# Caches, convolution weights and small parameters laid out partition-first by the host, one transfer each way

## The edit

The host now hands over and takes back the small arrays with the partition (channel modulo 128) as the outermost axis, and each becomes a single DMA of one contiguous run on each partition. Eight small inputs (`ln_pre`, `gnw`, `caw`, `cqw`, `a_log`, `dt_bias`; the last two repeated on all partitions) are one array `prm` of 128 x 77. `w_ab` is a separate array; before, it was cut out of `w_in`. `prm` is the first DMA that SP issues; `lnpost` has a semaphore of its own, that only stage `yn` waits for, and is issued last of the small ones. The short convolution's cache no longer goes to and from `ua` by DMA, but through new tiles `ha_s` (sample) and `ha` (prompt, two), which GpSimd copies; the store of it is issued at `uh` (slot 38b+40) and waits for the copy, and the waits of GpSimd and VectorE on `d_ta` ahead of block 1 and 17 are gone. New on GpSimd are a wait for the cache's arrival ahead of its loop, and four copies in all.

```diff
-        add(x0 + 2 * SLOTS - 2, 8, "ta", b)
...
-    cca = din("cca", [n_sseq, 2, 512])
-    ccq = din("ccq", [n_sseq, 3, 1536])
+    cca = din("cca", [128, 4, n_sseq, 2])
+    ccq = din("ccq", [128, 12, n_sseq, 3])
...
+    prm_d = din("prm", [128, P_TOT])
...
-    o_cap = dout("o_cap", [n_pseq, 2, 512])
-    o_cqp = dout("o_cqp", [n_pseq, 3, 1536])
+    o_cap = dout("o_cap", [n_pseq, 128, 4, 2])
+    o_cqp = dout("o_cqp", [n_pseq, 128, 12, 3])
...
+        ha = [sb("ha%d" % i, [128, 4, 2]) for i in range(2)]
+        ha_s = sb("ha_s", [128, 4, 4, 2])
...
+            e.dma_start(out=prm[:], in_=prm_d).then_inc(s["d_small"], 16)
             for st, i, x in order:
...
                     if i == 2:
-                        for dst, src in small:
-                            e.dma_start(out=dst, in_=src, allow_slow_non_contiguous=True).then_inc(s["d_small"], 16)
...
-                        for q in range(4):
-                            for k in range(3):
-                                e.dma_start(out=hist_s[:, :, q, k], in_=ccq[q, k].rearrange("(c p) -> p c", p=128),
...
-                            for k in range(2):
-                                e.dma_start(out=uv[:, :, q, k], in_=cca[q, k].rearrange("(c p) -> p c", p=128),
...
+                        e.dma_start(out=wab[:], in_=w_ab).then_inc(s["d_ab"], 16)
+                        e.dma_start(out=hist_s[:], in_=ccq).then_inc(s["d_cq"], 16)
+                        e.dma_start(out=ha_s[:], in_=cca).then_inc(s["d_ca"], 16)
+                        e.dma_start(out=lnpost_bc[:], in_=ln_post.partition_broadcast(128)).then_inc(s["d_lnpost"], 16)
                 elif st == "tq" and (b == 0 or ends(b)):
                     w.wait_ge(s["hout"], 6 * b + 6)
...
+                    if b == 0:
+                        e.dma_start(out=o_cqs, in_=hist_s[:]).then_inc(s["d_tq"], 16)
+                    else:
+                        e.dma_start(out=o_cqp[seq_of(b)], in_=hist_p[seq_of(b) % 2][:]).then_inc(s["d_tq"], 16)
+                elif st == "uh" and (b == 0 or ends(b)):
+                    w.wait_ge(s["ha"], 2 if b == 0 else seq_of(b) + 3)
+                    if b == 0:
+                        e.dma_start(out=o_cas, in_=ha_s[:]).then_inc(s["d_ta"], 16)
+                    else:
+                        e.dma_start(out=o_cap[seq_of(b)], in_=ha[seq_of(b) % 2][:]).then_inc(s["d_ta"], 16)
...
@@ gpsimd, ahead of its loop
-            w.wait_ge(s["d_small"], 16 * 12)
+            w.wait_ge(s["d_small"], 16)
             w.wait_ge(s["d_cst"], 16)
+            w.wait_ge(s["d_ca"], 16)
+            uv, _ = segs(0, ua, 2, 4)
+            e.tensor_copy(out=uv[:, :, :, 0:2], in_=ha_s[:]).then_inc(s["ha"], 1)
...
@@ gpsimd, stage uh
-                    if starts(b + 1):
-                        if b == 0:
-                            w.wait_ge(s["d_ta"], 128)
-                        e.memset(uv[:, :, 0, 0:2], 0.0).then_inc(s["uh"], 1)
...
+                    if b == 0:
+                        w.wait_ge(s["ha"], 1)
+                        e.tensor_copy(out=ha_s[:], in_=uv[:, :, :, ln:ln + 2]).then_inc(s["ha"], 1)
+                    elif ends(b):
...
+                        e.tensor_copy(out=ha[n % 2][:], in_=uv[:, :, 0, ln:ln + 2]).then_inc(s["ha"], 1)
+                    if b + 1 < NB:
+                        uv, ln = segs(1, ua, 2, 4)
+                        if starts(b + 1):
+                            w.wait_ge(s["ha"], 2 + seq_of(b + 1))
+                            e.memset(uv[:, :, 0, 0:2], 0.0).then_inc(s["uh"], 1)
```

More of the change, by code:

```diff
@@ L24 @@
 C_TOT = 1284
+P_LN, P_GN, P_CA, P_CQ, P_AL, P_DT = 0, 8, 9, 21, 69, 73
+P_TOT = 77
 def make_consts():
@@ L439, in _ @@
             w = Once(e)
-            small = [(lnpre_t[:], ln_pre.rearrange("(k p) -> p k", p=128)),
-                     (gnw_t[:], gnw_d.rearrange("(p o) -> p o", o=1)),
-                     (lnpost_bc[:], ln_post.partition_broadcast(128)),
-                     (dtb_bc[:], dt_bias.partition_broadcast(128)),
-                     (negA_bc[:], a_log.partition_broadcast(128))]
-            small += [(caw_t[:, :, j], caw[j].rearrange("(c p) -> p c", p=128)) for j in range(3)]
-            small += [(cqw_t[:, :, j], cqw[j].rearrange("(c p) -> p c", p=128)) for j in range(4)]
+            e.dma_start(out=prm[:], in_=prm_d).then_inc(s["d_small"], 16)
             for st, i, x in order:
@@ L473, in _ @@
+                        e.dma_start(out=hist_s[:], in_=ccq).then_inc(s["d_cq"], 16)
+                        e.dma_start(out=ha_s[:], in_=cca).then_inc(s["d_ca"], 16)
+                        e.dma_start(out=lnpost_bc[:], in_=ln_post.partition_broadcast(128)).then_inc(s["d_lnpost"], 16)
                 elif st == "tq" and (b == 0 or ends(b)):
                     w.wait_ge(s["hout"], 6 * b + 6)
-                    for q in range(4 if b == 0 else 1):
-                        dst = o_cqs[q] if b == 0 else o_cqp[seq_of(b)]
-                        for k in range(3):
-                            e.dma_start(out=dst[k].rearrange("(c p) -> p c", p=128), in_=hist(b)[:, :, q, k],
-                                        allow_slow_non_contiguous=True).then_inc(s["d_tq"], 16)
-                elif st == "ta" and (b == 0 or ends(b)):
-                    uv, ln = segs(b, ua, 2, 4)
-                    w.wait_ge(s["ua"], 2 * b + 2)
-                    for q in range(4 if b == 0 else 1):
-                        dst = o_cas[q] if b == 0 else o_cap[seq_of(b)]
-                        for k in range(2):
-                            e.dma_start(out=dst[k].rearrange("(c p) -> p c", p=128), in_=uv[:, :, q, ln + k],
-                                        allow_slow_non_contiguous=True).then_inc(s["d_ta"], 16)
@@ L899, in _ @@
                     w.wait_ge(s["ca"], 2 * b + x + 1)
-                    if b == 0:
-                        w.wait_ge(s["d_ca"], 128)
-                    else:
-                        w.wait_ge(s["uh"], b)
-                        if starts(b):
-                            w.wait_ge(s["d_ta"], 128 + 32 * seq_of(b))
+                    w.wait_ge(s["uh"], b)
                     e.tensor_tensor(out=uv[:, 2 * x:2 * x + 2, :, 2:2 + ln], in0=seg(b, bank("x", b, x)[:, 0:2 * nt(b)], 2),
@@ L1186, in make_in_maps, with rows_of_prompt, rows_of_sample @@
     cst = make_consts()
+    w = f(w_in[0])
+    prm = np.zeros((128, P_TOT), np.float32)
+    prm[:, P_LN:P_LN + 8] = f(ln_pre[0]).reshape(8, 128).T
+    prm[:, P_GN] = f(gdn_norm_w[0])
+    prm[:, P_CA:P_CA + 12] = f(conv_a_w[0]).reshape(3, 4, 128).transpose(2, 1, 0).reshape(128, 12)
+    prm[:, P_CQ:P_CQ + 48] = f(conv_qkv_w[0]).reshape(4, 12, 128).transpose(2, 1, 0).reshape(128, 48)
+    prm[:, P_AL:P_AL + 4] = f(a_log[0])
+    prm[:, P_DT:P_DT + 4] = f(dt_bias[0])
+    w_ab = f(w[:, 4096:4104].reshape(8, 128, 8).transpose(1, 0, 2))
     maps = []
     for c in range(n_cores):
+        mine = slice(c * n_sseq, (c + 1) * n_sseq)
         maps.append({
             "xp": f(x_prompt[c * n_pseq:(c + 1) * n_pseq]),
-            "xs": f(x_sample[c * n_sseq:(c + 1) * n_sseq]).reshape(-1, D),
-            "cca": f(cache_conv_a[0, c * n_sseq:(c + 1) * n_sseq]),
-            "ccq": f(cache_conv_qkv[0, c * n_sseq:(c + 1) * n_sseq]),
-            "sg": f(state_gdn[0, c * n_sseq:(c + 1) * n_sseq]),
-            "ln_pre": f(ln_pre[0]), "w_in": f(w_in[0]), "caw": f(conv_a_w[0]), "cqw": f(conv_qkv_w[0]),
-            "a_log": f(a_log[0]), "dt_bias": f(dt_bias[0]), "gnw": f(gdn_norm_w[0]),
-            "w_out": f(w_out[0]), "ln_post": f(ln_post[0]), "cst": cst,
-        })
-    return maps
+            "xs": f(x_sample[mine]).reshape(-1, D),
+            "cca": f(f(cache_conv_a[0, mine]).reshape(n_sseq, 2, 4, 128).transpose(3, 2, 0, 1)),
+            "ccq": f(f(cache_conv_qkv[0, mine]).reshape(n_sseq, 3, 12, 128).transpose(3, 2, 0, 1)),
+            "sg": f(state_gdn[0, mine]),
+            "prm": prm, "w_in": w, "w_ab": w_ab, "w_out": f(w_out[0]), "ln_post": f(ln_post[0]), "cst": cst,
+        })
+    return maps
+def rows_of_prompt(a):
+    n, _, c, r = a.shape
+    return np.ascontiguousarray(a.transpose(0, 3, 2, 1)).reshape(n, r, c * 128)
+def rows_of_sample(a):
+    _, c, n, r = a.shape
+    return np.ascontiguousarray(a.transpose(2, 3, 1, 0)).reshape(n, r, c * 128)
 def kernel(x_prompt, x_sample, cache_conv_a, cache_conv_qkv, state_gdn, ln_pre, w_in, conv_a_w,
@@ L1216 @@
     y_s = cat("ys").reshape(Bs, Ts, D)
-    return (y_p, y_s, cat("o_cap")[None], cat("o_cqp")[None], cat("o_gp")[None],
-            cat("o_cas")[None], cat("o_cqs")[None], cat("o_gs")[None])
+    cats = lambda k: np.concatenate([rows_of_sample(np.asarray(r[k])) for r in res], axis=0)
+    return (y_p, y_s, rows_of_prompt(cat("o_cap"))[None], rows_of_prompt(cat("o_cqp"))[None], cat("o_gp")[None],
+            cats("o_cas")[None], cats("o_cqs")[None], cat("o_gs")[None])
```

68 lines of the change are left out of this document (31 added, 37 removed).

## The program it belongs to

```python
def causal_dwconv(u, buf, w):          # u (B,T,C), buf (B,W-1,C), w (W,C)
    ucat = jnp.concatenate([buf.astype(u.dtype), u], axis=1)
    y = ucat[:, 0:t] * w[0]
    for j in range(1, width):
        y = y + ucat[:, j:j + t] * w[j]
    return y, ucat[:, t:]              # the new cache

h = rmsnorm(x, ln_pre); proj = h @ w_in
# split: B_a, C_a, X_a, Z_a (512 each), qkv (1536), Z_g (512), a_dec (4), b_beta (4)
conv_a, new_buf_a = causal_dwconv(c_a * x_a, buf_a, conv_a_w)      # cache: 2 rows of 512
y_a = b_a * conv_a * silu(z_a)
qkv, new_buf_qkv = causal_dwconv(qkv, buf_qkv, conv_qkv_w)         # cache: 3 rows of 1536
q, k, v = split(silu(qkv)); q, k = l2norm(q), l2norm(k)
g = -exp(a_log) * softplus(a_dec + dt_bias); beta = sigmoid(b_beta)
o, s_new = gated_delta_rule(q, k, v, g, beta, s0)
y_g = rmsnorm(o, gdn_norm_w) * silu(z_g)
y = x + rmsnorm(concat(y_a, y_g) @ w_out, ln_post)
```

## Baseline

| | us |
|---|---|
| median of 3 runs | 2559.94 (2551.41 to 2562.81) |
| the profiled execution, whole | 2549.61 |
| its span, core 5, the slowest | 2548.0 |
| spans of the 8 cores | 2521.3 to 2548.0 |

### Profiler output for the unedited kernel

The page is one execution under the profiler, slowest core; times in us unless marked ns, Lnnn a source line. Parts: engine busy times, 40 slices in busy tenths (PEclk is TensorE's granted clock), DMA queues, the critical chain, the costliest instruction groups (busy, mean ns, idle before and its releaser), DMA issues.

```text
span 2548.0 us, 60095 instructions; the slowest of 8 cores (2521.3 to 2548.0 us)
## 1 busy us (share of the span) xinstructions
PE 1933.3 (76%) x18689; PEld 1550.1 (61%) x18689; DVE 1793.1 (70%) x3923; ACT 1295.6 (51%) x2743; POOL 1163.5 (46%) x1876
## 2 busy tenths in 40 slices
PE   0240788888888888888877888888888888888864
PEld 0130566676666666666665667666666666666743
DVE  0320777777777777777766777788777777777764
ACT  0110455665555555555554555555566555555533
POOL 0010455454555555455543545455555455554533
PEclk9865889999999999999997989999999999999886
DMA  5798311111111111111134111111111111111071
GB/s 71 198 83 1 92 59 51 51 39 47 51 39 47 51 48 37 51 51 51 51 35 34 55 51 35 51 51 51 51 51 48 38 51 46 39 51 51 18 33 47
DMA packets 106774, 131.16 MB, mean 51 GB/s; under 512 B 70880, under 2 KB 76128, under 8 KB 106464
## 3 DMA queue, kind: packets, MB, share of 16 engines
q1 hardware_dynamic: 106464, 127.33, 23.8%
HBM read 91.52 MB, written 35.79 MB: 50 GB/s over the span
## 4 chain that ended last, share of the span: by engine, by line
PE 43%; DVE 20%; issue 16%; SPq 6%; POOL 4%; ACT 4%; DMA 3%; another core or an unknown queue 1%; DVEq 1%; ACTq 0%; POOLq 0%
PE ps_pP L538 18%; PE ps_pO L707 9%; DVE sb_accq L894 6%; SPq L478 3%; DMA sb_xres<-w_in 3%; PE ps_pG L620 3%; PE ps_pG L630 2%; PE ps_pP L569 2%; PE ps_pG L624 2%; DVE sb_yt L1024 2%; DVE sb_qm L950 2%; DVE sb_rv L974 1%; POOL sb_GTs L1122 1%; DVE sb_S L991 1%
## 5 line engine op out<-in xcount | busy, mean ns | idle before, releaser
L538 PE MATMUL ps_pP<-sb_hT,sb_w_in_bf 128*128 128x256 bf16 (+1 forms) x8448 | 1115.2, 284 | 129.2 <-DVE sb_w_in_bf L850 74.1
L538 PEld LDWEIGHTS ps_pP<-sb_hT,sb_w_in_bf 128*128 128x128 bf16 x8448 | 827.2, 103 | 264.6 <-issue 139.5
L894 DVE SCALAR_TENSOR_TENSOR sb_accq<-sb_pre,sb_cqw_t,sb_accq 128x256 f32<-128x256 f32 (+1 forms) x1188 | 593.6, 555 | 107.2 <-POOL sb_accq L1079 106.7
L967 DVE TENSOR_TENSOR sb_tm<-ps_pG,sb_tm 128x512 bf16<-128x512 f32 x390 | 268.0, 687 | 236.7 <-PE ps_pG L630 224.7
L797 ACT CAST sb_pm<-ps_pG 128x512 bf16<-128x512 f32 x390 | 227.9, 584 | 152.1 <-PE ps_pG L620 151.9
L1079 POOL TENSOR_SCALAR sb_accq<-sb_pre,sb_cqw_t 128x256 f32<-128x256 f32 (+1 forms) x396 | 197.1, 510 | 229.3 <-ACT sb_pre L759 226.7
L766 ACT ACTIVATE sb_qkvT<-sb_accq 128x512 bf16<-128x512 f32 (+1 forms) x198 | 123.7, 625 | 298.1 <-DVE sb_accq L894 298.0
L800 ACT CAST sb_qm<-ps_pG 128x512 bf16<-128x512 f32 x325 | 194.8, 599 | 0.0
L759 ACT COPY sb_pre<-ps_pP 128x512 f32<-128x512 f32 (+1 forms) x198 | 114.4, 578 | 152.6 <-PE ps_pP L538 148.9
L620 PE MATMUL ps_pG<-sb_pm,sb_qm 128*128 128x128 bf16 x1560 | 154.3, 222 | 35.3 <-ACT sb_qm L800 20.6
L630 PE MATMUL ps_pG<-sb_tm,sb_pm 128*128 128x128 bf16 x1560 | 152.0, 220 | 31.2 <-DVE sb_tm L967 31.2
(11 more groups left out here) (144 smaller groups left out, 3506.7 us busy)
## 6 DMA issues: line engine op xcount, KB each, us to landing
sb_xt<-xp SPq DMA_DIRECT2D x32, 1024.0 KB, 5.0
sb_xres<-xp SPq DMA_DIRECT2D x64, 512.0 KB, 4.2
yp<-sb_xres SPq DMA_DIRECT2D x64, 512.0 KB, 2.9
sb_xres<-w_in SPq DMA_DIRECT2D x22, 512.0 KB, 7.6
sb_yt<-w_in SPq DMA_DIRECT2D x10, 512.0 KB, 7.6
sb_xres<-w_out SPq DMA_DIRECT2D x5, 512.0 KB, 18.2
sb_yt<-w_out SPq DMA_DIRECT2D x3, 512.0 KB, 6.9
sb_xres<-sg SPq DMA_DIRECT2D x4, 256.0 KB, 3.9
```

The source lines that it names most:

```text
L538: ins = e.matmul(bank(kind, b, k)[:, hf * nt(b):(hf + 1) * nt(b)], lhsT=w_in_bf[:, kk, c * 128:(c + 1) * 128], rhs=hT[b % 2][:, kk, 0:nt(b ...
L894: e.scalar_tensor_tensor(out=av[:, c], in0=pv[:, c, :, j:j + ln], scalar=cqw_t[:, c0 + c, j:j + 1], in1=av[:, c], op0=ALU.mult, op1=ALU.ad ...
L967: e.tensor_tensor(out=tsum(t, x)[:], in0=heads(pG[2]), in1=tsum(t, x - 1)[:], op=ALU.add).then_inc(s["lte"], 1)
```

## Expected

Three disturbed places, where 4-byte runs fill the DMA queues, were taken to be all at stake: 33 + 91 + 19 + 8 = 151 us off 2549.6 gives 2398.6, with half the offset 2403; range 2378 to 2431.

## Measured

The kernel now needs 6.8% less time.

The changed kernel takes **2386.76 us** in the median of four executions (2384.10 to 2420.09; 2386.63 without the longest) where the kernel before, on the same chip, took 2559.89 (2551.41 to 2562.81). The ratio is 0.9325, with a 95% interval of 0.9297 to 0.9354, so it is 6.5 to 7.0% faster. The 2420.09, like some single executions further down, is one in which four cores ran at a lower granted clock than the others; comparisons leave such executions out. The forecast was 2403, with 2378 to 2431.

A forecast was written before the change was run, and what follows sets the result against it.

The forecast's parts named there:

- The even part stays: Undisturbed stretches: 34.4 us a tile at clock 0.94 expected to stay, since no transfer the change touches lies there.
- The rival of the clock: Even part: TensorE's clock may live on the pauses; at 0.85 the kernel takes 2615, slower than before; chance 2%.
- The start: First weights: small loads issued early, piece 0 converted at 25 us, piece 3 at 34.2 instead of 67.1; 33 us gained.
- the rival of a slower stream: Weight loading: cores starting closer together lose more, 29 pieces cost 17 us more, 2420; chance 9%.
- The stall of block 0: Before block 1's convolution: piece 35 converted at 169.3 instead of 262.2; 91 us gained, between 81 and 94.3.
- the backlog: Block 0: ScalarE and TensorE ran ahead during the stall and VectorE found that work ready; 2 us taken off 93.
- The end of the first sequence: Tile 30 took 54.6 us where 35.8 were due, as 5632 four-byte elements fill the engines; 19 us gained.
- the rival that the middle and the end stay: Sequence ends: the gap could belong to the turn of the sequence; 27 us come back, 2430; chance 6%.
- My own account of the gap: End of first sequence: TensorE's queue did not go on, taken for code waiting for the same DMA engines.
- The end of the second: Same stores at the second sequence's end: tile 61 took 39.9 us against a mean of 34.4; 8 us gained.
- Small transfers cost nothing to speak of: New transfers of 128 runs: 0.6 us each besides landing, even at the rate of 4-byte runs.
- From the profile to the median: Profiled run lay 10.3 us below the median of three; half added, so 2398.6 becomes 2403.

The follow-up runs named there:

- e2: Changed kernel with block 0's cache stores as 12 + 8 DMAs of 4-byte runs again, no engine waiting for them: 2510.5 us, +124.
- e3: Changed kernel with the two prompt sequences' cache stores as 3 + 2 DMAs of 4-byte runs each, no engine waiting: 2429.1 and 2443.3 us, +42 and +57.
- e4: Changed kernel with its transfers cut into as many DMAs as before, but in contiguous runs, parameters behind weight piece 2: 2395.5 us, +9.
- e10: Changed kernel with 18 extra loads at block 16, 27,648 read runs of 4 bytes, nothing waiting: 2384.2, 2385.2 and 2387.6 us, no cost.
- e5: Changed kernel with block 0's two cache stores still one DMA each, but cut into 18,432 and 4096 runs of 4 bytes: 2456.5 us, +70.
- e8: Changed kernel with constants, wab and caches issued ahead of weight pieces 0 to 2, and a fourth weight staging buffer: 2377.6 us, -9.1.

## Review

### Why the prediction was right, and where it was off

*The even part stays.* Right: 34.5 us a tile at 0.93 and 0.94. The rival of the clock falls with it, though TensorE rests less.

*The start: 33, measured 34.8.* The steps held. Constants and caches were foreseen at 17 us (VectorE began at 17.9, GpSimd at 18.6), piece 0 at 25 (26.1), piece 3 at 34.2 (32.3). Piece 3 was issued at 26.9 and converted 5.4 us later, not 7.9, which more than makes up for the 1.1 by which piece 0 was late. The stream behind kept its pace, 35.9 us ahead at piece 31, so the rival of a slower stream falls on this core.

*The stall of block 0: 91, measured 96.8, beyond the upper bound of 94.3.* This is the first mis-sized term. It is 3.6 + 94.8 - 1.6. The 3.6: piece 32 came 38.4 us earlier, piece 3 only 34.8. Of this 1.1 was gained by piece 31 already, in the stream of the weights. The other 2.5 lie between pieces 31 and 32, where the kernel before had been issuing its stores since 145.4 and VectorE stood for 2.81 us, from 152.97 to 155.78, with no recorded release; in the changed kernel it stands for 0.47 there.

```profile
155.78 0.42 DVE L923 TENSOR_TENSOR sb_acc<-ps_pP,sb_acc 128x256 f32<-128x256 f32 x1 [2.81 <-remote]
```

My bound started the stall at 165.8, when VectorE stopped, and left out what happened in the 20 us ahead of that. The 94.8: from piece 32 to 35 it took 6.6 us where it had been 101.3; I had put 8.4, as the pieces of `w_out` landed in 5.3 to 5.6 and not in the 7 to 8 of `w_in`. The 1.6 is the backlog, for which I took off 2. Of the cause e2 says: the wait of `uh` was what ended last, but the same queue held piece 35 too, which I had named as late next, and without the wait the weights would have been as late.

*The end of the first sequence: 19, measured 18.2.* By e3 it belongs to the stores, so the rival that the middle and the end stay, at 2430, is out. The rule that I set beside it, of the Trainium skill ("Runtime: NRT & Kernel Launch", "Instruction fetch mechanics", crossing a block of code is mostly hidden), is not tested by this: the gap went with the stores, whatever the engines were waiting for in it. My own account of the gap, that code waits for the same DMA engines, is neither shown nor refuted: engines stood with no recorded release (6.46 and 5.81 us in e3), but no experiment held up code alone.

*The end of the second: 8, measured 14.2.* The second mis-sized term. I took only tile 61's interval, and held it against the mean of 34.4, saying that a shorter one was due; the due ones are 31.5 and 30.6, and tile 62 had lost 5.2 us too. A glance at one more interval of the earlier trace rows would have shown it.

*Small transfers cost nothing to speak of.* They don't, with 128 runs each. By the rule of the Trainium skill in "DMA: Bandwidth & Descriptors", "Specifications", they are still short of the line rate. No run here measures that rate; e4, with 12,384 packets below 512 bytes in place of 4640, costs 9 us, all of them at the start, so nothing speaks against leaving it out of the sum.

*From the profile to the median.* I added 5 to the profiled time, half of an offset of 10.3; the changed kernel's median lies 2.7 above its own. All together the forecast was 16 us too high, in rounded terms: 6 from the stall, 6 from the end, 2 each from the start, the offset and what no landmark accounts for, less 1 in the middle. All but one err the same way, and the 2386.8 lies less than 2 us above the lower end of my own range, 2385 to 2418.

*The checks.* 4640 packets below 512 bytes, where "some 6000 and a thousand" were foreseen: I had overestimated what would stay. All intervals between stores of y behind the start are below 38 us (the largest 36.7), and no wait is put down to a release that isn't found.

### What to carry to other kernels

Count the runs of a transfer, not its bytes: 88 KB of caches, written in 22,528 runs of 4 bytes, cost 70 to 124 us here in one place and 28 to 37 spread out, and nothing that can be seen when the host takes them partition-first. If a wait for such a store is on the path, removing the wait isn't enough, since the weights or rows behind it in the same queue take its place; remove the runs. When the trace shows a full DMA stretch, measure what it does to the work ahead of the visible stall and to the intervals after it, for both ends were undersized here.

### What the runs showed of the hardware that was not expected

- Read and written runs of 4 bytes differ by far, by the time per packet: 9 ns for a read one (e10), 85 for a written one at block 0 of the kernel before (1.09 x 113 x 16 / 23,302), 152 at the store of a prompt's caches (e3).
- One core's 4-byte stores slow its neighbour's large loads: 512 KB in 31.6 us instead of 7.5, with 73 small packets of its own, while the other six cores' pieces landed in 6.9 to 8.4 (e2).
- The time isn't always booked on the transfer that causes it: the store of 18,432 runs took SyncE 0.40 us to issue, the weight behind it 44.06 (e5).
- With eight cores reading weights at once, the slowest takes them in at about 200 GB/s (197 and 208), and a fourth buffer only makes each piece land later (7.5 to 9.3 us and more) (e8).
- SyncE held for 32 us in the even part costs nothing (e10).
